# Embedding gate in seven block products for three pairs of token tiles

**Trace summary.** How to read it: one execution, slowest core, us unless ns; L and a number is a source line. 1 busy time by engine, 2 the same in 40 slices (tenths; PEclk the granted TensorE clock), 3 DMA queues, 4 the chain that set the end, 5 groups by cost and what they waited for, 6 DMA issues and landing times.

```text
span 1330.3 us, 17488 instructions
## 1 busy us (share of the span) xinstructions
PE 1312.1 (99%) x6636; PEld 1072.0 (81%) x6636; DVE 680.8 (51%) x1285; ACT 575.5 (43%) x1106; POOL 352.0 (26%) x239
## 2 busy tenths in 40 slices
PE   8999999999999999999999999999999999999998
PEld 6788877888888778788888888888877888888887
DVE  6354655556522677786633435555557337435222
ACT  6355455553222577676422245555554223223210
POOL 4122212222434311130244512221211443213100
PEclk9999999999999999999999999999999999999999
DMA  6111112111111200000111211111001114422111
GB/s 214 63 41 41 46 36 57 52 32 52 49 48 32 67 30 16 17 20 21 52 52 32 81 61 33 51 51 42 32 24 41 48 40 167 140 81 70 58 40 40
DMA packets 25712, 72.18 MB, mean 54 GB/s; under 512 B 2808, under 2 KB 4728, under 8 KB 25504
## 3 DMA queue, kind: packets, MB, share of 16 engines
q1 hardware_dynamic: 25632, 71.09, 16.9%
HBM read 66.86 MB, written 4.23 MB: 53 GB/s over the span
## 4 chain that ended last, share of the span: by engine, by line
PE 90%; DVE 4%; ACT 3%; issue 1%; DMA 1%; POOL 1%; SPq 0%; ACTq 0%; DVEq 0%; POOLq 0%
PE ps L934 18%; PE ps L953 14%; PE ps L1290 13%; PE ps L1548 7%; PE ps L1528 6%; PE ps L1175 5%; PE ps L1342 5%; PE ps L1331 2%; PE ps L973 2%; PE ps L1112 2%; PE ps L1028 2%; PE ps L1260 2%; PE ps L1554 2%; PE ps L1406 2%; PE ps L1143 1%; PE ps L1234 1%
## 5 line engine op out<-in xcount | busy, mean ns | idle before, releaser
L728 POOL TENSOR_TENSOR w_lo<-stage,w_hi 128x1024 fp32r<-128x1024 f32 (+2 forms) x84 | 190.3, 2265 | 577.5 <-ACT w_hi L1598 577.5
L1598 ACT CAST w_hi<-stage 128x1024 fp32r<-128x1024 f32 (+2 forms) x92 | 91.3, 992 | 198.0 <-PE ps L934 125.9
L2148 DVE TENSOR_TENSOR pt_lo<-ps,pt_hi 128x512 fp32r<-128x512 f32 (+2 forms) x160 | 97.1, 607 | 80.6 <-ACT pt_hi L1962 40.3
L953 PE MATMUL ps<-h_hi,w_hi 128*128 128x512 f32 x272 | 110.3, 405 | 0.0
L934 PE MATMUL ps<-h_hi,w_hi 128*128 128x512 f32 x352 | 108.9, 391 | 0.7 <-POOL w_lo L728 0.7
L934 PE MATMUL ps<-h_lo,w_hi 128*128 128x512 f32 x352 | 108.5, 389 | 0.0
L934 PE MATMUL ps<-h_hi,w_lo 128*128 128x512 f32 x352 | 108.4, 389 | 0.0
L1290 PE MATMUL ps<-h_hi,w_hi 128*128 128x512 f32 x256 | 106.8, 417 | 0.0
L953 PE MATMUL ps<-h_hi,w_lo 128*128 128x512 f32 x272 | 106.2, 391 | 0.0
L953 PE MATMUL ps<-h_lo,w_hi 128*128 128x512 f32 x272 | 106.1, 390 | 0.0
L1290 PE MATMUL ps<-h_hi,w_lo 128*128 128x512 f32 x256 | 100.5, 392 | 0.0
(11 more groups left out here) (386 smaller groups left out, 3059.3 us busy)
## 6 DMA issues: line engine op xcount, KB each, us to landing
stage<-in_w_gates SPq DMA_DIRECT2D x24, 512.0 KB, 3.6
stage<-in_w_qkvg_a SPq DMA_DIRECT2D x19, 512.0 KB, 4.4
stage<-in_w_qkvg_c SPq DMA_DIRECT2D x16, 512.0 KB, 3.6
m<-in_x_tok SPq DMA_DIRECT2D x8, 512.0 KB, 6.4
stage<-in_w_branch SPq DMA_DIRECT2D x8, 512.0 KB, 3.7
y_plain<-in_x_tok SPq DMA_DIRECT2D x8, 512.0 KB, 3.7
stage<-in_w_pg SPq DMA_DIRECT2D x16, 256.0 KB, 3.0
out<-y_plain SPq DMA_DIRECT2D x16, 256.0 KB, 2.0
```

The source lines that it names most:

```text
L728: nc.gpsimd.tensor_tensor(dst, stage[:, staged, 0:width], f32(hi), ALU.subtract).then_inc(w_ready, 1)
L953: done = mm(ps[:, half_bank(T), :], w[:, slot, k * P:(k + 1) * P], h[:, k, g * SEQ:(g + 1) * SEQ], start=k == 0 and part == 0, stop=k == K ...
L1598: nc.scalar.copy(dst, stage[:, staged, 0:width]).then_inc(w_hi_done, 1)
L2148: sub = lambda out, whole, hi: nc.vector.tensor_tensor(out, whole, f32(hi), ALU.subtract)
```

**Starting point.**

| what | value |
|---|---|
| time, median of 3 runs | 1333.02 us (1332.42 to 1333.21) |
| profiled execution, first to last instruction | 1330.3 us |
| TensorE matmul busy | 1312.1 us, 99% |
| VectorE / ScalarE / GpSimd busy | 51% / 43% / 26% |
| chain that ended last, TensorE's share | 90% |
| granted TensorE clock, mean | 1.000 |
| first `embed` starts, last TensorE work ends | 1211.3 us, 1325.7 us |

**Computes.**

```python
def mixer_layer(x, p_i, ...):                 # x: 2 requests of 512 tokens, 1024 wide
    ...                                       # three attention branches, merged into m
    x = x + rms_norm(m @ w_out, post_g)
    x = x + jax.nn.sigmoid(x @ w_pg) * (p_i @ w_pe)   # w_pg 1024x1024, w_pe 256x1024
    return x
```

**Modification.** The first two token tiles keep the old `embed` for both halves. The other six tiles form three pairs. For a pair, the gate is a 2x2 block product: blocks of A are tile x depth half, blocks B11 to B22 of `w_pg` are depth half x column half. It is computed with seven block products (12 matmuls each: four chunks, three passes) in place of eight, from sums of blocks. Four sums of weight blocks (T1 to T4) are formed once on VectorE, from the right half and a left half that is loaded a second time; ScalarE makes their high parts, VectorE the low parts of T1, T2 and T4, and GpSimd those of T3. Each pair has four sums of transposed token blocks on VectorE, and partial results are copied out of PSUM by ScalarE and added by VectorE. The right half of `w_pg` is now loaded into buffers of its own, ahead of `w_pe`; its splits come before the third `embed`. The number of embedding matmuls and transposes stays.

```diff
-KEPT = 6
-EMBEDS = [(t, 0) for t in range(KEPT)] + [(0, 1), (1, 1), (6, 0), (6, 1), (7, 0), (7, 1)] \
-    + [(t, 1) for t in range(2, KEPT)]
-FIRST_USE = [EMBEDS.index((t, 0)) for t in range(TILES)]
+PLAIN_EMBEDS = 4
+E_PAIRS = 3
+PG1_ORDER = [k for c in range(4) for k in (c, 4 + c)]
+PRODUCTS = ["11", "21", 4, 2, 1, 3, "22"]
+PRODUCT_BANK = [0, 1, 2, 0, 3, 0, 3]
+EMBEDDED_BANK = [1, 1, 2, 1]
+EMBEDS = [(0, 0), (1, 0), (0, 1), (1, 1)] \
+    + [(2 * p + 2 + j, half) for p in range(E_PAIRS) for j, half in [(0, 0), (1, 0), (1, 1), (0, 1)]]
...
+        p_parts = lambda t: (s_r[:, t % 4 // 2, t % 2, 0:256], s_r[:, t % 4 // 2, t % 2, 256:512])
...
+        extra = lambda t: flat(t)[:, TOK:TOK + SEQ]
+        pg1_raw = halves(flat(v_hi_plain)[:, 0:TOK]) + halves(flat(v_lo_plain)[:, 0:TOK]) + halves(spare) \
+            + [extra(v_hi_plain), extra(v_lo_plain)]
+        t4_lo = halves(spare_r) + [extra(v_hi), extra(v_lo)]
+        u2_home, p5_home = y[:, 0, 512:1024], y[:, 1, 512:1024]
+        s1_home, s2_home = halves(stage[:, 0, :])
+        p1_home, p4_home = halves(stage[:, 1, :])
...
+        def sum_home(which, c):
+            if which == 4:
+                return tables_r[:, c * 512:(c + 1) * 512], t4_lo[c], pg1_raw[UNITS + c]
+            row = {1: 0, 2: 4, 3: 6}[which] + c // 2
+            hi, lo, raw_sum = [part[:, row, c % 2 * 512:(c % 2 + 1) * 512] for part in (h_hi, h_lo, h_lo_plain)]
+            return hi, lo, pg1_raw[c] if which == 1 else raw_sum
+        def unit_parts(u):
+            cols = slice(u % 2 * 512, (u % 2 + 1) * 512)
+            return [part[:, cols] for part in lhs[u % 4 // 2]]
+        def unit_raw(i):
+            return [ps[:, 4, :], ps[:, 5, :], ps[:, 7, :], s2_home, s1_home, ps[:, 6, :], ps[:, 5, :]][i]
...
+            for k in range(KC):
+                sp.dma_start(pg1_raw[k], w_pg[KC + k]).then_inc(x_in[k], 16)
             for c in range(2):
                 load_w(N_PE + c, c, w_pe[c])
+            sp.wait_ge(w_ready, LEAD + N_PE + 2)
 
             def store(e):
                 t, half = EMBEDS[e]
                 sp.wait_ge(o_ready, LEAD + e + 1)
                 sp.dma_start(out[t][:, half * 512:(half + 1) * 512], o_tile(e % 2)).then_inc(o_stored[e % 2], 16)
 
-            for c in range(2):
-                load_w(N_PG[1] + c, c, w_pg[KC + c])
+            for c in range(UNITS):
+                if c >= 2:
+                    sp.wait_ge(w_sums, LEAD + c - 1)
+                for k in (c, UNITS + c):
+                    sp.wait_ge(x_in[k], 32)
+                    sp.dma_start(pg0_again(k), w_pg[k]).then_inc(x_in[k], 16)
             for e in range(len(EMBEDS)):
-                if 1 <= e < KC // 2:
-                    for c in range(2):
-                        load_w(N_PG[1] + 2 * e + c, c, w_pg[KC + 2 * e + c])
                 store(e)
...
-            for k in range(KC):
+            for n, k in enumerate(PG1_ORDER):
                 cols = slice(k * 512, (k + 1) * 512)
-                split_w(N_PG[1] + k, k % 2, dst=pg_parts[1][1][:, cols], width=512, hi=pg_parts[1][0][:, cols])
+                pool.wait_ge(pg1_hi_done, LEAD + n + 1)
+                nc.gpsimd.tensor_tensor(pg_parts[1][1][:, cols], pg1_raw[k], f32(pg_parts[1][0][:, cols]),
+                                        ALU.subtract).then_inc(pg1_ready, 1)
+            for c in range(UNITS):
+                hi, lo, raw_sum = sum_home(3, c)
+                pool.wait_ge(w_sums_hi_done, LEAD + 3 * c + 3)
+                nc.gpsimd.tensor_tensor(lo, raw_sum, f32(hi), ALU.subtract).then_inc(pg1_ready, 1)
...
+            def embed_product(e, bank):
+                t, half = EMBEDS[e]
+                p_hi, p_lo = p_parts(t)
+                pe.wait_ge(p_split, LEAD + t + 1)
+                pe.wait_ge(x2_ready, LEAD + TILES)
+                for k in range(2):
+                    for part, (a, w) in enumerate([(p_hi, w_hi), (p_hi, w_lo), (p_lo, w_hi)]):
+                        done = mm(ps[:, bank, :], a[:, k * P:(k + 1) * P], w[:, k, half * 512:(half + 1) * 512],
+                                  start=k == 0 and part == 0, stop=k == 1 and part == 2)
+                done.then_inc(pe_done, 1)
...
+            def gate_product(p, i):
+                which, bank, u = PRODUCTS[i], PRODUCT_BANK[i], 7 * p + i
+                e = PLAIN_EMBEDS + 4 * p
+                adds = i in (3, 5, 6)
+                if i == 0 and p:
+                    pe.wait_ge(c_ready, LEAD + 4 * p - 1)
+                elif i in (0, 2):
+                    pe.wait_ge(o_ready, LEAD + e - 1)
+                elif i in (1, 4):
+                    pe.wait_ge(o_ready, LEAD + e)
+                else:
+                    pe.wait_ge(partials, LEAD + 4 * p + {3: 1, 5: 3, 6: 4}[i])
+                pe.wait_ge(unit_ready, LEAD + u + 1)
+                hi, lo = unit_parts(u)
+                for c in range(UNITS):
+                    if which in (1, 2, 3, 4):
+                        if p == 0 and which == 3:
+                            pe.wait_ge(pg1_ready, LEAD + KC + c + 1)
+                        elif p == 0:
+                            pe.wait_ge(w_sums_ready, LEAD + {4: 1, 2: 5, 1: 9}[which] + c)
+                        w_hi_part, w_lo_part, _ = sum_home(which, c)
+                    else:
+                        k = c + UNITS * (which != "11")
+                        w_hi_part, w_lo_part = [part[:, k * 512:(k + 1) * 512] for part in pg_parts[which == "22"]]
+                    for part, (a, w) in enumerate([(hi, w_hi_part), (hi, w_lo_part), (lo, w_hi_part)]):
+                        done = mm(ps[:, bank, :], a[:, c * P:(c + 1) * P], w,
+                                  start=c == 0 and part == 0 and not adds,
+                                  stop=c == UNITS - 1 and part == 2, skip_group_check=adds)
+                done.then_inc(unit_done, 1)
+            def gate_embedding(p, r):
+                e = PLAIN_EMBEDS + 4 * p + r
+                if r == 0:
+                    pe.wait_ge(c_ready, LEAD + 4 * p + 1)
+                elif r == 2:
+                    pe.wait_ge(partials, LEAD + 4 * p + 2)
+                else:
+                    pe.wait_ge(o_ready, LEAD + e - [0, 0, 0, 1][r])
+                embed_product(e, EMBEDDED_BANK[r])
+            def seven_products(p):
+                for i in range(3):
+                    gate_product(p, i)
+                gate_embedding(p, 0)
+                for i in range(3, 5):
+                    gate_product(p, i)
+                if p < E_PAIRS - 1:
+                    turn_x2(2 * p + 4)
+                gate_product(p, 5)
+                if p < E_PAIRS - 1:
+                    turn_x2(2 * p + 5)
+                gate_embedding(p, 1)
+                gate_product(p, 6)
+                for r in range(2, 4):
+                    gate_embedding(p, r)
 
             for c in range(2):
                 out_tile(0, c)
@@ -1565,14 +1685,16 @@
             turn_x2(0)
             out_tile(TILES // 2 - 1, 1)
             pe.wait_ge(x2_ready, LEAD + TILES - 1)
-            for e in range(len(EMBEDS)):
-                if e == 0 or e == KEPT:
-                    half = e // KEPT
-                    pe.wait_ge(w_ready, LEAD + N_PG[half] + KC)
-                    pe.wait_ge(w_ready, LEAD + N_PE + 2)
-                if e + 1 in FIRST_USE:
-                    turn_x2(FIRST_USE.index(e + 1))
+            pe.wait_ge(w_ready, LEAD + N_PG[0] + KC)
+            pe.wait_ge(w_ready, LEAD + N_PE + 2)
+            for e in range(PLAIN_EMBEDS):
+                if e == 2:
+                    pe.wait_ge(pg1_ready, LEAD + KC)
+                if e < 3:
+                    turn_x2(e + 1)
                 embed(e)
+            for p in range(E_PAIRS):
+                seven_products(p)
...
+            def sums_hi(which, c):
+                hi, _, raw_sum = sum_home(which, c)
+                nc.scalar.copy(hi, raw_sum).then_inc(w_sums_hi_done, 1)
+            def unit_hi(p, i):
+                u = 7 * p + i
+                if i < 3:
+                    act.wait_ge(x2_turned, LEAD + 2 * p + 3 + i // 2)
+                else:
+                    act.wait_ge(unit_sums, LEAD + 4 * p + [3, 2, 1, 4][i - 3])
+                if u < 4:
+                    act.wait_ge(pe_done, LEAD + 3 + u // 2)
+                else:
+                    act.wait_ge(unit_done, LEAD + u - 3)
+                nc.scalar.copy(unit_parts(u)[0], unit_raw(i)).then_inc(unit_hi_done, 1)
+            def save_a21(p):
+                act.wait_ge(x2_turned, LEAD + 2 * p + 4)
+                act.wait_ge(w_sums, LEAD + UNITS)
+                act.wait_ge(unit_ready, LEAD + 7 * p)
+                nc.scalar.copy(s1_home, ps[:, 6, :]).then_inc(unit_hi_done, 1)
+            def save(p, i, home, bank):
+                act.wait_ge(unit_done, LEAD + 7 * p + i + 1)
+                act.wait_ge(c_ready, LEAD + 4 * p)
+                nc.scalar.copy(home, ps[:, bank, :]).then_inc(partials, 1)
```

(219 more changed lines are left out.)

**Effect.** About level: a run takes 0.23% more time than it did.

The changed kernel takes 1335.82 us (median of 15 runs, 1334.22 to 1337.03); the kernel before takes 1332.51 us in the same rounds. The ratio is 1.0023 (95% interval 1.0016 to 1.0030): 3.3 us slower, where 6.7 us faster was forecast.

A forecast was written before the change was run, and what follows sets the result against it. The prediction took TensorE to bound the kernel where the change acts. Products gain 8.2 us, the end 0.5 us, waits cost 2 us: 6.7 us gained, 1326.3 us forecast, between 1323.3 and 1330.5 us.

The forecast's parts named there:

- The gain: Gate products of the three pairs: seven products of 12 matmuls in place of eight remove 8.2 us of TensorE time.
- The sums on VectorE: Before the fourth product: sixteen weight sums at about half of 1.70 us each while GpSimd works, some 12 us.
- The wait: In the first pair, before the fourth product: TensorE waits 0 to 2 us for VectorE; all waits together put at 2 us.
- w_pe behind 2 MB of loads: At the first embed step: w_pe arrives behind 2 MB more of loads, which may delay the step by 0 to 3 us.
- The end: After the gate's last product: two embedding products (2.7 us) can hide the last addition and tanh (0.61 us); counted as 0.5 us.
- The way to the other side: Late w_pe and VectorE's serial queue each stall TensorE about 5 us, ending at 1335 us; chance of slower 0.05.

**Why the prediction was wrong.**

The main cause of the slowdown is that VectorE's operations with two SBUF operands run beside GpSimd's low parts. A weight sum of 128x512 took 1.64 to 1.78 us there and 0.69 us when GpSimd rested, so the sixteen sums took 20.2 us where they take 11.3 us nearly alone. The outputs of the first four embed steps come between and behind them on VectorE, and TensorE waited 5.9 us for two of them and then ran its matmuls slowly for a while. With GpSimd's low parts cut to 64 of 512 columns and VectorE's program untouched, the kernel took 1325.2 us instead of 1335.8; with idle work of about the old amount put back on GpSimd, which nothing waits for, it took 1333.1 us.

What the Trainium skill, in "SBUF — State Buffer", section "Who interferes with whom", says bears on this: a VectorE instruction with two SBUF inputs contends with a GpSimd instruction that reads SBUF, and one with at most one SBUF input, outside certain modes, does not. The trace agrees: the output operation that reads PSUM stayed at 0.68 us beside GpSimd, the one with both inputs in SBUF went from 0.69 to 1.05 us.

The kernel before already showed such a price, in a second row of the line from which the prediction took its price for a sum (groups by form, 1130 to 1331 us):

```profile
L2762 DVE TENSOR_TENSOR m<-s,y_plain 128x1024 f32<-128x1024 f32 x2 | 5.4, 2676 | 0.1
```

One of these two 1024-wide additions took 3.34 us beside GpSimd's split of w_pe (2.40 us). With GpSimd at rest such an addition took 1.23 us (kernel after, at 1202.75 us).

Point by point:

- **The gain: right.** Seven products of 12 matmuls in place of eight were to remove 2.7 us for each pair. The second pair took 26.35 us where two tiles took 29.0 us, a gain of 2.6 us. With GpSimd's low parts cut, where nothing but 0.5 us waits in the stretch, the whole change gains about 7 us (0.55%).
- **The sums on VectorE: mis-sized, the step that failed.** The prediction priced a sum at about half of the 1.70 us of a 1024-wide addition, some 12 us for all sixteen (by that price it is 13.6), and took that figure to hold while GpSimd works. They took 20.2 us: nine of them ran beside a low part on GpSimd and paid about 1.0 us on top of their own 0.69 us.
- **The wait: put too low and in the wrong place.** 0 to 2 us were expected before the fourth product. TensorE waited 3.15 and 2.77 us, before the third and the fourth embed step, because the outputs of the first and the second step are queued behind eight and sixteen sums.
- **The clock: not in the sum at all.** Behind these two waits TensorE's granted clock fell; two stretches of 10 us had a mean of 0.83, between 2.4 and 1.2 GHz, and twice for some 3 us matmuls came every 0.43 us in place of 0.23. The fourth embed step's gate block took 7.30 us instead of 5.44, the third's 7.2 us: 3.6 us more in two steps.
- **w_pe behind 2 MB of loads: right.** 0 to 3 us were allowed; GpSimd's split of w_pe held TensorE for 0.9 us in this trace, and not at all in the traces of the six experiments, which load the same. GpSimd's low parts of the right half were to end near 1225 us; they ended at 1228.1 us, 13.0 us for eight instead of 11.3, and held TensorE for 0.4 us.
- **The end: right.** 0.5 us was to be gained, because tanh no longer follows the last matmul. From TensorE's last matmul to the end it is 1334.8 - 1330.8 = 4.0 us, before 1330.3 - 1325.7 = 4.6 us.
- **The way to the other side, at 1335 us: near in number, half right in its reason.** It had the late w_pe and VectorE's queue stall TensorE by about 5 us each. VectorE's queue did, by 5.9 us; w_pe did not, and the slow matmuls, which it hadn't named, added 3.6 us. That its number came so close is in part luck.

In the profiled execution, waits of 0.9 + 0.4 + 3.15 + 2.77 + 0.5 = 7.7 us and 3.6 us of slow clock make 11.3 us, against 8.2 us gained by the products and 0.6 us at the end: 2.5 us slower. The two profiled executions differ by 4.5 us (the medians by 3.3). Of the rest, 0.8 us was lost before the changed part, where TensorE ended its last `out_tile` matmul at 1211.2 us instead of 1210.4 (in the experiments, with the same matmuls up to there, at 1210.5 to 1211.1 us); the other 1.2 us is spread over pieces that ran a little longer, such as 5.83 and 5.66 us in place of 5.44 for two blocks of 24 matmuls in the first pair.

The four low parts of T3 (one of the four kinds of weight sums) on GpSimd cost by themselves: with them on VectorE the kernel took 1331.1 us, 0.9991 of the time before. With all twelve low parts of this stretch on VectorE it took 1330.2 us, 0.9980; there every sum took 0.69 us, and TensorE still waited 3.3 us for two outputs, so the order and amount of VectorE's work keep a share of the loss. An order that puts outputs ahead of sums, with GpSimd as it is, only moved the wait to a product (5.5 us; 1334.3 us). Whether a better order helps, with or without GpSimd, was not tried.

**What to carry to other kernels.**

Work moved to GpSimd isn't free for VectorE: here each low part that ran beside VectorE's two-operand work cost it about 1.0 us, more than the 0.6 us that VectorE needs to make the low part itself. Price an operation by a row in which the neighbour does what it will do after the change, and look for whether both operands lie in SBUF. When an engine's queue turns from slack into the critical one, add the cost of what follows a wait too: waits of TensorE of 3.15 and 2.77 us cost 1.7 and 1.9 us more in slow matmuls. A longer wait didn't cost more: with T3's low parts on VectorE, one of 2.2 us was followed by a gate block of 8.61 us in place of 5.44, and with the idle work on GpSimd one of 5.8 us by a block of 7.14 us.

**What was not expected of the hardware.**

Beside GpSimd's subtractions of 512 columns a VectorE sum took 1.7 us, beside those of 256 columns 1.0 to 1.1 us: the loss grows with the size of GpSimd's pieces, and more than in proportion (about 1.0 and 0.35 us). In the first case GpSimd was slower too, 1.74 us a piece against 1.30 us alone, and the two queues advanced in step, one instruction of each every 1.70 us; in the second, one of each every 1.0 us. If each instruction shut the other engine out for its whole length, the first step would be 0.69 + 1.30 = 2.0 us, so they overlap in part. The smaller pieces also differ in that they read one block twice; what the two engines share in detail stays open.
